# Conditioning vectors by column tiles: c stands in the array, and its matrix streams past

## The chip, the cores and the metric

The kernel runs on one core of one Trainium2 chip. The metric is the device time of one execution in microseconds (us), the median of three runs. TensorE is called PE below, VectorE DVE, ScalarE ACT, GpSimd POOL and the engine that issues most transfers SP. All data are float32 in HBM.

## The reference, cut to what matters

The whole program is three blocks on a sequence of 512 tokens with 1024 features: an even mixer, an odd mixer, and a block with four branches and a feed-forward part. The first two blocks are conditioned: from a vector c (for x) and a vector c_ctx (for a context of 256 tokens) come a shift, a scale and a gate per feature.

```python
sc, scc = silu(c), silu(c_ctx)                      # [1, 1024], [1024]
for l in range(2):
    shift, scale, gate = split(sc @ mod_w[l] + mod_b[l], 3)       # mod_w[l]: 1024 x 3072
    hx = rmsnorm(x, norm_g[l]) * (1 + scale) + shift
    if l == 0:
        shift_c, scale_c, _ = split(scc @ mod_w[0] + mod_b[0], 3)
        hc = rmsnorm(ctx, norm_g[0]) * (1 + scale_c) + shift_c
        _, h_ctx = rglru_branch(hc @ w_in[:, 3072:4096], p, 0)    # context: only the last state
        out_x = even_mixer(hx, h_ctx)
    else:
        out_x = odd_mixer(hx)
    x = x + gate * out_x
```

The even mixer gates u = va * sigmoid(vg), convolves it over 31 positions, runs eight heads of a linear recurrence in both directions, and multiplies both results by silu gates before the output product. What follows the odd mixer is not touched by the change in what it computes.

## The kernel before, in words

Features lie on the 128 partitions in 8 tiles, tokens along the free dimension. Weights come in 292 chunks of 128x1024 through a ring of four buffers. SP loads a chunk (L360), ACT rounds it to its high part (`hi`, L389), DVE subtracts to get the low part (`lo`, L816), and PE multiplies each 128x128 block in three products, high by high, high by low and low by high (`three`, L1436 to L1441). `ahead(...)` on ACT and on DVE converts the chunk three places further on; `ready(...)` on PE waits for DVE's part. Each engine runs its own instruction stream in order; semaphores join them. No planner is involved: the order of the code is the order of the queues.

The conditioning matrices are two times 24 tiles of 128 output features, each 1024 deep. The tiles 0 to 15 (shift and scale of block 0, for c and c_ctx) are needed before anything else: ACT's queue loads them into `mod0` in four transfers of 2 MB, PE makes of each a row of 2x512 (`mod_rows`, L1454: the two columns silu(c), silu(c_ctx) stand in the array as 128x2, the matrix streams past 128 columns at a time), ACT copies the rows out (L443, L449), and PE turns them into columns (`mod_columns`, L1462), to which DVE adds the bias (L869). Only then do the two norms begin (`norm_high`, `norm_low`).

The other 32 tiles (gate of block 0, all of block 1) go one at a time, 512 KB each, through two buffers `mraw` (POOL, L371 to L374), and PE does each with the matrix standing as 128x128 and two columns streaming past (`mod_chunk`, L1468 to L1472): eight float32 products of 128x2, straight into columns of bank 2. One chunk stands in each of the eight turns of the context loop (L1504), two in each of the eight turns of the x loop (L1520, L1525), four behind that loop (L1547), two before and two behind the sum of squares of the next norm (L1575 to L1581). DVE adds the biases once, behind the x loop (L1049 to L1051), and for the last four behind the norm (L1095).

A turn i of the context loop is on PE: xc (8 blocks of 256 columns), vg, va (8 blocks of 512 each), the mod chunk, gc (4 blocks of 256). ACT in its order (L488 to L501): convert a chunk, copy xc's result out (`xp`), wait for DVE's short convolution, round it (`u_hi`), convert, tanh of vg, convert two, then the gates out of gc's result (`head_gates`) and two square roots (`head_roots`). DVE (L984 to L997): the convolution, the gate product, the drive and two scans. A turn of the x loop has on PE xb, chunk, gb, chunk, ga, gx (4 blocks of 512) and dg (16 blocks of 512); ACT ends its turn with `yb_hi` (L526), which waits for DVE's scans of that turn; DVE carries also 15 taps of the long convolution (L1011).

Of the kernel before, what the change touches and what calls it, by code (L numbers as in the profile page):

```python
# [11 lines left out]
MOD_RING = 2  # L12
# [26 lines left out]
def vector_columns():  # L39
    at, cols = 0, {}  # L40
    for name, n in (
        ("c", NT), ("c_ctx", NT), ("norm_g", 2 * NT), ("mod_b", 2 * 3 * NT),
        ("conv_w", NT * CONV_K), ("conv_b", NT), ("ln_g", NT), ("ln_b", NT),
        ("sconv_w", NT * SCONV_K), ("sconv_b", NT), ("b_r", 2 * NT), ("b_i", 2 * NT), ("lam", 2 * NT),
        ("od_scale", 2 * NT), ("final_g", NT), ("norm1_g", NT), ("conv_a_w", 2 * SHORT_K),
        ("ssm_conv_w", 4 * SSM_K), ("ssm_conv_b", 4), ("dt_bias", NB * NH), ("a_log", NB * NH),
        ("ssm_d", 2), ("ssm_norm_g", 2), ("norm2_g", NT), ("final_g2", NT), ("w_dt", NT * NH),
    ):
        cols[name] = at
        at += n  # L50
    return cols, at
# [41 lines left out]
def bank_uses():  # L93
# [27 lines left out]
    "vec x ctx cst cst2 out hi lo mm mod_mm v a zero eps pad sil sp_z sp_e wdt rows cols rows_c x_sum x_sq fsum f_sq "  # L121
    "norm_t norm_hi norm_lo xp conv uhi ulo gread e2 mv sq thr scan sig uu "
    "ushi uslo tgt sgb sgat sga cpe csum yact ybhi yblo mod_v ymu usum usq yln ysil yga yhi yalo res xsq xsum "
    "lpad lcp dhi dsub dlo gsil gy gyhi gylo ores osq osum hsum "
# [3 lines left out]
    "wres wg whi wsq wsum wlo fg fsil fup fr fhi flo fres fsq fss fin"  # L128
# [40 lines left out]
def program(nc, wts, modw, vecs, consts, x_in, ctx_in, out):  # L169
# [41 lines left out]
    s_mraw = [ctx.enter_context(nc.semaphore(f"s_mraw{s}")) for s in range(MOD_RING)]  # L211
# [25 lines left out]
    mraw = p("mraw", MOD_RING * CW)  # L237
# [12 lines left out]
    tg = p("tg", T)  # L250
    mod0 = at("mod0", 16 * CW, o_sga)
# [6 lines left out]
    csil = small[:, 0:2 * NT]  # L258
# [12 lines left out]
    cs3 = csil.rearrange("p (k two) -> p k two", two=2)  # L271
# [66 lines left out]
    def mod_slot(n, o=0, w=CW):  # L338
        s = n % MOD_RING * CW
        return mraw[:, s + o:s + o + w]  # L340

# [36 lines left out]
    def act():  # L378
# [62 lines left out]
        for j in range(2):  # L441
            e.wait_ge(S["rows"], j + 1)
            fn(rows0[0:2, j * T:(j + 1) * T], bank(2 + j)[0:2, :], ACT.Copy).then_inc(S["rows_c"], 1)  # L443
# [3 lines left out]
        for j in range(2, 4):  # L447
            e.wait_ge(S["rows"], j + 1)
            fn(rows0[0:2, j * T:(j + 1) * T], bank(2 + j)[0:2, :], ACT.Copy).then_inc(S["rows_c"], 1)  # L449
# [37 lines left out]

        for i in range(NT):  # L488
            ahead("xc", i)
            product("xc", i)  # L490
            head_input(i, TC, 4)
            ahead("vg", i)
            product("vg", i)
            if i:
                e.wait_ge(S["uu"], i)
            fn(tg[:, :], bank(1), ACT.Tanh, scale=0.5).then_inc(S["sig"], 1)
            ahead("va", i)
            ahead("gc", i)
            product("gc", i)
            head_gates(i, TC, [bank(5, TC), bank(5, TC, TC), bank(6, TC), bank(6, TC, TC)])  # L500
            head_roots(i, TC)  # L501

        e.wait_ge(S["uu"], NT)
        for i in range(NT):
            ahead("xb", i)
            if i:
                product("dg", i - 1, 1)
# [18 lines left out]
            fn(tile(yb_hi, i), u[:, :], ACT.Copy).then_inc(S["ybhi"], 1)  # L526

# [279 lines left out]
    def dve():  # L807
# [64 lines left out]
        def bias_mod1(t0, t1, b):  # L872
            own.did(tt(third(modv1[:, t0:t1]), bank(b, 2 * (t1 - t0), 16 + 2 * t0).rearrange("p (k two) -> p k two", two=2)[:, :, 0:1],
                       third(cols("mod_b", t1 - t0, 24 + t0)), ALU.add))
# [21 lines left out]
        own.did(e.memset(eps_ln, 4e-5))  # L896
        e.memset(eps_sq, EPS * EPS).then_inc(S["eps"], 1)
# [101 lines left out]
        for i in range(NT):  # L999
# [14 lines left out]
            ahead("xb", i)  # L1014
            e.wait_ge(S["ushi"], i + 1)
# [33 lines left out]
        e.wait_ge(S["mod_mm"], 28)  # L1049
        bias_mod1(0, 20, 2)  # L1050
        bias_mod0(16, 24, 2).then_inc(S["mod_v"], 1)  # L1051
        own.wait()
# [42 lines left out]
        e.wait_ge(S["mod_mm"], 32)  # L1095
        bias_mod1(20, 24, BANK_OF[0])
# [56 lines left out]
        for f in range(NT):  # L1153
# [3 lines left out]
            stt(tile(X, f), bank(f % 2), modv1[:, 16 + f:17 + f], tile(X, f), ALU.mult, ALU.add).then_inc(S["ores"], 1)  # L1157
# [225 lines left out]
        for f in range(NT):  # L1383
            ahead("wo", f)
            product("wo", f)
            tt(tile(X, f), bank(f % 4), tile(X, f), ALU.add).then_inc(S["wres"], 1)
            e.wait_ge(S["wres"], f + 1)
            ts(xg[f % 2], tile(X, f), col("norm2_g", f), None, ALU.mult).then_inc(S["wg"], 1)
            if f:
                e.wait_ge(S["wsq"], f + 1)  # L1390
                if f > 1:
                    e.wait_ge(S["wsum"], f - 1)
                tt(s1[:, :], s1[:, :], sqa[:, :], ALU.add).then_inc(S["wsum"], 1)
# [19 lines left out]
        for f in range(NT):  # L1413
# [13 lines left out]
    def pe():  # L1427
# [63 lines left out]
        for i in range(NT):  # L1491
# [3 lines left out]
            blocks(bank(4, TC), c, hc_hi, hc_lo, w=TC, sem=S["norm_lo"] if i == 0 else None).then_inc(S["mm"], 1)  # L1495
            c = ready("vg", i)
# [7 lines left out]
            mod_chunk(i, bank(2, 2, 2 * i))  # L1504
# [10 lines left out]
        for i in range(NT):  # L1515
# [4 lines left out]
            mod_chunk(8 + 2 * i, bank(2, 2, 16 + 4 * i))  # L1520
# [4 lines left out]
            mod_chunk(9 + 2 * i, bank(2, 2, 18 + 4 * i))  # L1525
# [21 lines left out]
        for n in range(24, 28):  # L1547
            mod_chunk(n, bank(2, 2, 2 * n))
# [3 lines left out]
        def yb(f):  # L1552
# [3 lines left out]
            if f == 5:  # L1556
                e.wait_ge(S["mod_v"], 1)
# [265 lines left out]
        e.wait_ge(S["wsum"], NT - 1)  # L1823
# [9 lines left out]
        for f in range(NT):  # L1833
            for n, k0, nk in ((0, 0, 8), (1, 8, 8), (2, 16, FFN_TILES - 16)):
# [42 lines left out]
def lay_out(a):  # L1877
# [55 lines left out]
    for f, q in enumerate(tiles_of(a["w_o_2"][0])):  # L1933
# [5 lines left out]
    modw = np.concatenate([tiles_of(a["mod_w"][0]), tiles_of(a["mod_w"][1])])  # L1939
# [14 lines left out]
        "w_dt": wdt.reshape(NT, P, NH).transpose(1, 0, 2).reshape(P, NT * NH),  # L1954
    }
# [20 lines left out]
```

## Time and profile before

| | |
|---|---|
| median of 3 runs | 1827.26 us (1826.8 to 1828.82) |
| the profiled execution | 1828.44 us, its span 1827.1 us |
| mean granted PE clock | 0.976 |
| busy share of the span | PE 96%, PE weight load 77%, DVE 58%, ACT 42%, POOL 1% |
| matmul records of `mod_chunk` (L1471) | 512, busy 66.7 us |
| matmul records of `mod_rows` (L1459) | 256, busy 31.7 us |

A float32 product shows as two matmul records. Ends of matmul records are modelled, so the distance between two starts is the better measure of what a product costs. "Idle before" with an arrow names what ended a wait. A granted clock of 1.00 is 2.4 GHz, 0.50 is 1.2 GHz.

### The profile page before, as it was taken

The page shows a single profiled execution, that of the slowest core. Times are in us where ns is not written, and L with a number is a line of the kernel's source. Part 1 is how long each engine was busy: PE and PEld are TensorE (multiplying, and loading weights), DVE is VectorE, ACT ScalarE, POOL GpSimd, SP SyncE. Part 2 cuts the span into 40 slices and gives each one's busy share as a digit, 9 for nine tenths or more (in the row PEclk, how much of TensorE's full clock was granted, in tenths as well). Part 3 has the DMA queues.
Part 4 walks back from the last instruction along what each step waited for, and adds up shares of the span by engine and source line. Part 5 has one row for each costly group of instructions (what it writes and reads, how often), then busy time and mean ns, then how long its engine had stood idle before and what let it go on. Part 6 is the DMA issues. An engine that isn't in the chain of part 4 may idle for free.

```text
span 1827.1 us, 19870 instructions
## 1 busy us (share of the span) xinstructions
PE 1749.3 (96%) x8054; PEld 1411.2 (77%) x8054; DVE 1059.6 (58%) x1450; ACT 758.7 (42%) x1028; POOL 18.9 (1%) x39
## 2 busy tenths in 40 slices
PE   6899999999999999999889998999989999999996
PEld 4688888888778788888677865776778788888885
DVE  4766799899775756663455353444546644444333
ACT  3587654654442433333333544433433332322221
POOL 0000000000000000000000000000000000000000
PEclk9999999999898999999999998999999999999998
DMA  7344433333323232223222121222122222323321
GB/s 313 118 169 141 159 116 125 129 116 127 120 90 102 81 103 93 92 93 104 91 70 84 55 69 46 67 72 69 65 75 92 92 93 93 102 95 103 101 96 46
DMA packets 49963, 185.81 MB, mean 102 GB/s; under 512 B 5392, under 2 KB 5392, under 8 KB 49616
## 3 DMA queue, kind: packets, MB, share of 16 engines
q1 hardware_dynamic: 42624, 155.21, 25.2%
q0 software_dynamic: 4848, 17.80, 3.0%
q10 hardware_dynamic: 2400, 11.53, 1.6%
q8 instruction: 64, 1.05, 0.2%
q14 instruction: 27, 0.22, 0.0%
HBM read 182.42 MB, written 2.10 MB: 101 GB/s over the span
## 4 chain that ended last, share of the span: by engine, by line
PE 84%; DVE 7%; ACT 6%; issue 2%; ACTq 1%; DMA 0%; DVEq 0%
PE banks L1439 25%; PE banks L1441 24%; PE banks L1440 24%; PE banks L1471 2%; PE banks L1703 2%; ACT w_hi L389 1%; PE banks L1459 1%; PE banks L1452 1%; PE banks L1725 1%; PE banks L1747 1%; PE banks L1793 1%; DVE w_lo L816 1%; DVE u L950 1%; ACTq L415 1%; DVE h_lo L889 1%
## 5 line engine op out<-in xcount | busy, mean ns | idle before, releaser
L1439 PE MATMUL banks<-h_hi,w_hi 128*128 128x512 f32 x1408 | 559.3, 397 | 10.5 <-DVE h_lo L825 5.0
L1441 PE MATMUL banks<-h_hi,w_lo 128*128 128x512 f32 x1408 | 551.8, 392 | 0.0
L1440 PE MATMUL banks<-h_lo,w_hi 128*128 128x512 f32 x1408 | 551.4, 392 | 0.0
L816 DVE TENSOR_TENSOR w_lo<-raw,w_hi 128x1024 fp32r<-128x1024 f32 x292 | 355.4, 1223 | 290.1 <-ACT w_hi L389 289.8
L389 ACT ACTIVATE w_hi<-raw 128x1024 fp32r<-128x1024 f32 x292 | 304.2, 1051 | 153.9 <-PE banks L1441 142.5
L1439 PEld LDWEIGHTS banks<-h_hi,w_hi 128*128 128x128 f32 x1408 | 265.9, 189 | 79.1 <-issue 13.5
L1441 PEld LDWEIGHTS banks<-h_hi,w_lo 128*128 128x128 f32 x1408 | 266.2, 189 | 56.8
L1440 PEld LDWEIGHTS banks<-h_lo,w_hi 128*128 128x128 f32 x1408 | 266.5, 189 | 53.9 <-issue 0.7
L1011 DVE SCALAR_TENSOR_TENSOR U<-U,vec 128x512 f32<-128x512 f32 x112 | 83.3, 744 | 0.0
L1439 PE MATMUL banks<-y_hi,w_hi 128*128 128x512 f32 x192 | 76.9, 400 | 5.6 <-ACT gs L689 5.5
L1441 PE MATMUL banks<-y_hi,w_lo 128*128 128x512 f32 x192 | 75.7, 394 | 0.0
L1471 PEld LDWEIGHTS banks<-small,mraw 128*128 128x128 f32 x512 | 69.4, 213 | 7.7 <-DMA mraw<-modw 5.6
L1440 PE MATMUL banks<-y_lo,w_hi 128*128 128x512 f32 x192 | 75.3, 392 | 0.0
L1471 PE MATMUL banks<-small,mraw 128*128 128x2 f32 x512 | 66.7, 262 | 4.4 <-DMA mraw<-modw 4.4
L1439 PE MATMUL banks<-f_hi,w_hi 128*128 128x512 f32 x176 | 69.3, 394 | 0.0
L1441 PE MATMUL banks<-f_hi,w_lo 128*128 128x512 f32 x176 | 69.0, 392 | 0.0
L1440 PE MATMUL banks<-f_lo,w_hi 128*128 128x512 f32 x176 | 68.3, 388 | 0.0
L689 ACT ACTIVATE gs<-banks 128x512 f32<-128x512 f32 x32 | 19.1, 598 | 111.0 <-PE banks L1441 111.0
L1441 PE MATMUL banks<-us_hi,w_lo 128*128 128x512 f32 x128 | 50.4, 394 | 0.0
L1440 PE MATMUL banks<-us_lo,w_hi 128*128 128x512 f32 x128 | 50.4, 394 | 0.0
L1439 PE MATMUL banks<-us_hi,w_hi 128*128 128x512 f32 x128 | 50.4, 394 | 0.0
L1439 PEld LDWEIGHTS banks<-y_hi,w_hi 128*128 128x128 f32 x192 | 36.5, 190 | 15.6 <-issue 4.4
(349 smaller groups left out, 2283.9 us busy)
## 6 DMA issues: line engine op xcount, KB each, us to landing
raw<-weights SPq DMA_DIRECT2D x292, 512.0 KB, 3.2
mraw<-modw POOLq DMA_DIRECT2D x32, 512.0 KB, 4.0
mod<-modw ACTq DMA_DIRECT2D x4, 2048.0 KB, 23.1
X<-x_in ACTq DMA_DIRECT2D x1, 2048.0 KB, 13.5
out<-X SPq DMA_DIRECT2D x4, 512.0 KB, 2.7
ctx_x<-ctx_in ACTq DMA_DIRECT2D x1, 1024.0 KB, 19.8
cst<-consts POOLq DMA_DIRECT2D x1, 448.0 KB, 3.6
vec<-vecs POOLq DMA_DIRECT2D x1, 291.0 KB, 6.5
```

The costliest lines, as they stand in the source:

```text
L389: fn(slot(w_hi, c), slot(raw, c), ACT.Copy).then_inc(S["hi"], 1)
L415: e.dma_start(mod0[:, j * 4 * CW:(j + 1) * 4 * CW].rearrange("p (a n) -> p a n", a=4), modw[4 * j:4 * j + 4, :, :].rearrange("a p n -> p a ...
L689: fn(gs[j][:, :], bank(4 + j), ACT.Sigmoid).then_inc(free("mg", br, half, j), 1)
L816: tt(slot(w_lo, c), slot(raw, c), slot(w_hi, c).bitcast(F32), ALU.subtract).then_inc(S["lo"], 1)
L889: stt(tile(lo_t, j, w), tmps[j % 3][:, 0:w], shift(j), tile(hi_t, j, w).bitcast(F32), ALU.add, ALU.subtract).then_inc(S["norm_lo"], 1)
L950: m = stt(u[:, 0:w], xp[:, k:k + w], sw(k), u[:, 0:w], ALU.mult, ALU.add)
L1011: m = stt(acc, src, wk, acc, ALU.mult, ALU.add)
L1439: mm(o, wh, r_hi, start=start, stop=False)
L1440: mm(o, wh, r_lo, start=False, stop=False)
L1441: return mm(o, wl, r_hi, start=False, stop=stop)
L1471: last = mm(o, mod_slot(n, k * P, P), csil[:, 2 * k:2 * k + 2], start=k == 0, stop=k == KC - 1)
L1703: last = mm(banks[p0:p0 + HD, OUT * 512 + n * P:(OUT + 1) * 512], v[:, n * 256 + h * HD:n * 256 + (h + 1) * HD], blk(w, n), start=n == 0, ...
```

## The change

All conditioning products now hold the vectors in the array. The silu results stand in `cs` as eight tiles of 128x32, with c in the first and c_ctx in the second column of each and zeros in the rest. The matrix streams past 512 columns at a time. The eight tiles of one group of 512 outputs go in two halves of four; the four of a half write the four strips of 32 partitions of one bank. ("Halves spread one to each head" are these four.) So a bank holds four partial sums of c and four of c_ctx, on partitions 32q and 32q+1. ACT copies the whole bank (128x512) to SBUF, and PE adds the partial sums while it turns the row into columns, by four products with a two-column selector `pick`.

For the late tiles a unit is one half: 1 MB of the matrix in one buffer `mraw`, 16 units, one in each turn of both loops. Each second turn (n = 2, 4, ..., 16) has `mod_turn` on PE, `mod_copy` on ACT and `mod_bias` on DVE for the group that was finished the turn before. The chunks behind the loop and around the norm are gone.

```diff
+        def mod_half(b, half, src, a):
+            for q in range(4):
+                last = mm(bank(b)[32 * q:32 * q + 32, :], cs[:, (4 * half + q) * 32:(4 * half + q + 1) * 32],
+                          src[:, a + q * T:a + (q + 1) * T], start=half == 0, stop=half == 1)
+            return last
         def mod_rows(j):
             e.wait_ge(s_mod0[j], 16)
-            for t in range(4):
-                for k in range(KC):
-                    w = mod0[:, (4 * j + t) * CW + k * P:(4 * j + t) * CW + (k + 1) * P]
-                    last = mm(bank(2 + j)[0:2, t * P:(t + 1) * P], csil[:, 2 * k:2 * k + 2], w, start=k == 0, stop=k == KC - 1)
-            last.then_inc(S["rows"], 1)
+            mod_half(2 + j, 0, mod0, 2 * j * MOD_W)
+            mod_half(2 + j, 1, mod0, (2 * j + 1) * MOD_W).then_inc(S["rows"], 1)
...
-                last = e.transpose(bank(6, 2, 2 * t), rows0[0:2, t * P:(t + 1) * P], ident[0:2, 0:2])
+                last = mm(bank(6, 2, 2 * t), rows0[:, t * P:(t + 1) * P], pick, start=True, stop=True)
...
-        def mod_chunk(n, o):
-            e.wait_ge(s_mraw[n % MOD_RING], 16 * (n // MOD_RING + 1))
-            for k in range(KC):
-                last = mm(o, mod_slot(n, k * P, P), csil[:, 2 * k:2 * k + 2], start=k == 0, stop=k == KC - 1)
-            last.then_inc(S["mod_mm"], 1)
+        def mod_unit(n):
+            e.wait_ge(s_mraw, 16 * (n + 1))
+            if n % 2 == 0 and n:
+                e.wait_ge(S["mod_b"], n // 2)
+            mod_half(2, n % 2, mraw, 0).then_inc(S["mrow"] if n % 2 else S["mod_mm"], 1)
+        def mod_turn(n):
+            if n % 2 == 0 and n:
+                e.wait_ge(S["mrow_c"], n // 2)
+                for t in range(4):
+                    last = mm(bank(2, 2, 2 * t), mrow[:, t * P:(t + 1) * P], pick, start=True, stop=True)
+                last.then_inc(S["mcol"], 1)
...
 # PE, context loop:  xc ... then
+            mod_turn(i)
             c = ready("vg", i)
...
-            mod_chunk(i, bank(2, 2, 2 * i))
+            mod_unit(i)
             c = ready("gc", i)
 # PE, x loop:  xb ... then
-            mod_chunk(8 + 2 * i, bank(2, 2, 16 + 4 * i))
+            mod_turn(NT + i)
             c = ready("gb", i)
...
-            mod_chunk(9 + 2 * i, bank(2, 2, 18 + 4 * i))
+            mod_unit(NT + i)
 # ACT
+        def mod_copy(n):
+            if n % 2 == 0 and n:
+                e.wait_ge(S["mrow"], n // 2)
+                fn(mrow[:, :], bank(2), ACT.Copy).then_inc(S["mrow_c"], 1)
         for i in range(NT):
             ahead("xc", i)
+            mod_copy(i)
             product("xc", i)
...
             ahead("xb", i)
+            mod_copy(NT + i)
             if i:
                 product("dg", i - 1, 1)
 # DVE
             ahead("xc", i)
+            mod_bias(i)
             head_input(i, TC, lambda: None)
...
             ahead("xb", i)
+            mod_bias(NT + i)
             e.wait_ge(S["ushi"], i + 1)
 # POOL
-        for n in range(32):
-            if n >= MOD_RING:
-                e.wait_ge(S["mod_mm"], n - MOD_RING + 1)
-            e.dma_start(mod_slot(n), modw[16 + n, :, :]).then_inc(s_mraw[n % MOD_RING], 16)
+        for n in range(16):
+            if n:
+                e.wait_ge(S["mod_mm" if n % 2 else "mrow"], (n + 1) // 2)
+            e.dma_start(mraw[:, :], modw[8 + n, :, :]).then_inc(s_mraw, 16)
```

`mod_turn`, `mod_copy` and `mod_bias` are also called once with 2 * NT behind the x loop. The matrix is laid out anew in HBM, so that each of its transfers has runs of 8 KB per partition instead of 4 KB; `cs` is zeroed by a small memset on DVE at the start, the scratch of POOL's transfers is halved, and later parts of the kernel use shared semaphores (`res`, `xsq`, `xsum`) where each had its own, with the same waits.

## Rows read from the trace of the kernel before

**Rows 1.** Windows: length, busy PE, PEld, DVE, ACT, POOL, then PE's clock, DMA, GB/s.
```profile
104.00:121.00 17.00, 17.00 (x101) 15.08 (x101) 11.45 (x21) 12.73 (x22) 0.53 (x1) 1.00 0.46 155
241.00:276.00 35.00, 35.00 (x172) 29.27 (x172) 32.07 (x44) 19.31 (x26) 1.44 (x3) 1.00 0.37 120
```
**Rows 2.** Timeline of PE, context loop: start us, duration us, engine, line, operation.
```profile
110.19 1.84 PE L1471 MATMUL banks<-small,mraw 128*128 128x2 f32 x16
111.90 0.36 PE L1439 MATMUL banks<-u_hi,w_hi 128*128 128x256 f32 x1
...
116.25 0.40 PE L1439 MATMUL banks<-h_hi,w_hi 128*128 128x512 f32 x1
...
127.19 1.84 PE L1471 MATMUL banks<-small,mraw 128*128 128x2 f32 x16
```
**Rows 3.** Timeline of ACT, context loop.
```profile
104.05 0.37 ACT L460 ACTIVATE xp<-banks 128x256 f32<-128x256 f32 x1
108.62 0.42 ACT L464 ACTIVATE u_hi<-u 128x256 fp32r<-128x256 f32 x1 [4.21 <-DVE u L950]
...
113.70 0.46 ACT L474 ACTIVATE tr<-banks,small 128x256 f32<-128x256 f32 x1
...
121.08 0.36 ACT L460 ACTIVATE xp<-banks 128x256 f32<-128x256 f32 x1
```
**Rows 4.** Timeline of PE, x loop.
```profile
239.50 1.84 PE L1471 MATMUL banks<-small,mraw 128*128 128x2 f32 x16
...
273.48 1.84 PE L1471 MATMUL banks<-small,mraw 128*128 128x2 f32 x16
```
**Rows 5.** Timeline of ACT, x loop.
```profile
244.09 0.64 ACT L526 ACTIVATE yb_hi<-u 128x512 fp32r<-128x512 f32 x1 [10.01 <-DVE u L1040]
...
245.58 0.64 ACT L508 ACTIVATE us_hi<-U 128x542 fp32r<-128x542 f32 x1
...
257.59 0.69 ACT L474 ACTIVATE tr<-banks,small 128x512 f32<-128x512 f32 x1
...
483.13 0.63 ACT L526 ACTIVATE yb_hi<-u 128x512 fp32r<-128x512 f32 x1 [9.66 <-DVE u L1040]
```
**Rows 6.** Busy time by windows, where PE's clock falls and where it rises.
```profile
474.50:475.00 0.50, 0.50 (x5) 0.50 (x6) 0.40 (x2) 0.00 (x0) 0.36 (x1) 0.79 0.91 336
...
593.80:597.75 3.95, 3.95 (x11) 2.54 (x10) 3.95 (x7) 2.17 (x3) 0.00 (x0) 0.51 0.00 0
```
**Rows 7.** Timeline of PE, end of the x loop and next norm.
```profile
471.96 0.40 PE L1441 MATMUL banks<-us_hi,w_lo 128*128 128x512 f32 x1
...
481.04 6.99 PE L1471 MATMUL banks<-small,mraw 128*128 128x2 f32 x32 [4.40 <-DMA mraw<-modw]
487.89 2.05 PE L1452 MATMUL banks<-csum,cst 128*128 128x512 f32 x2
...
585.16 2.05 PE L1452 MATMUL banks<-s,cst 128*128 128x512 f32 x2
```
**Rows 8.** Timeline of PE, start.
```profile
14.17 15.70 PE L1459 MATMUL banks<-mod,small 128*2 128x128 f32 x128 [14.17 <-ACT small L424]
29.80 1.12 PE L1452 MATMUL banks<-tg,cst 128*128 128x512 f32 x2
31.60 7.15 PE L1459 MATMUL banks<-mod,small 128*2 128x128 f32 x64 [0.68 <-DMA mod<-modw]
...
40.06 0.70 PE L1452 MATMUL banks<-tg,cst 128*128 128x256 f32 x2 [1.31 <-DVE tg L857]
```
**Rows 9.** Timeline of DVE, start and before the second norm.
```profile
19.55 5.46 DVE L857 TENSOR_TENSOR tg<-tg,aa 128x512 f32<-128x512 f32 x7
...
51.20 0.26 DVE L869 TENSOR_TENSOR small<-banks,vec 128x16 f32<-128x16 f32 x2 [4.61 <-PE banks L1465]
...
582.76 0.69 DVE L1090 TENSOR_TENSOR s<-s,s 128x512 f32<-128x512 f32 x1 [0.70 <-ACT s L553]
```
**Rows 10.** Landing times of the four transfers into `mod0`.
```profile
DMA to landing us min/median/max: 9.0/23.1/34.4
```

More of the change, by code:

```diff
@@ L11 @@
 NB = T // P
-MOD_RING = 2
+MOD_W = 4 * T
 RING = 4
@@ L120 @@
 SEMS = (
-    "vec x ctx cst cst2 out hi lo mm mod_mm v a zero eps pad sil sp_z sp_e wdt rows cols rows_c x_sum x_sq fsum f_sq "
+    "vec x ctx cst cst2 out hi lo mm mod_mm v a zero eps pad sil sp_z sp_e wdt rows cols rows_c mrow mrow_c mcol mod_b x_sum x_sq fsum f_sq "
     "norm_t norm_hi norm_lo xp conv uhi ulo gread e2 mv sq thr scan sig uu "
     "ushi uslo tgt sgb sgat sga cpe csum yact ybhi yblo mod_v ymu usum usq yln ysil yga yhi yalo res xsq xsum "
-    "lpad lcp dhi dsub dlo gsil gy gyhi gylo ores osq osum hsum "
+    "lpad lcp dhi dsub dlo gsil gy gyhi gylo osq osum hsum "
     "bk4 bk5 bk6 bk7 ya_hi ya_lo yb_hi yb_lo yc_hi yc_lo yd_hi yd_lo ctap cact dtm dts dte dta "
@@ L210, in program @@
     s_mod0 = [ctx.enter_context(nc.semaphore(f"s_mod0_{j}")) for j in range(4)]
-    s_mraw = [ctx.enter_context(nc.semaphore(f"s_mraw{s}")) for s in range(MOD_RING)]
+    s_mraw = ctx.enter_context(nc.semaphore("s_mraw"))
     def tile(t, f, w=T, stride=None, o=0):
@@ L250, in program @@
     tg = p("tg", T)
+    cs = p("cs", 32 * NT)
+    mrow = p("mrow", T)
     mod0 = at("mod0", 16 * CW, o_sga)
@@ L270, in program @@
     cb2, gn, nsp8 = small[:, 354:362], small[:, 362:370], small[:, 370:386]
-    cs3 = csil.rearrange("p (k two) -> p k two", two=2)
+    cs3 = cs[:, :].rearrange("p (k m) -> p k m", m=32)
+    pick = cols("pick", 2)
     mv0 = modv0.rearrange("p (k two) -> p k two", two=2)
@@ L442, in act @@
             e.wait_ge(S["rows"], j + 1)
-            fn(rows0[0:2, j * T:(j + 1) * T], bank(2 + j)[0:2, :], ACT.Copy).then_inc(S["rows_c"], 1)
+            fn(tile(rows0, j), bank(2 + j), ACT.Copy).then_inc(S["rows_c"], 1)
         root(2, rstd_c[:, 0:TC], 1, eps_rms, D, TC)
@@ L448, in act @@
             e.wait_ge(S["rows"], j + 1)
-            fn(rows0[0:2, j * T:(j + 1) * T], bank(2 + j)[0:2, :], ACT.Copy).then_inc(S["rows_c"], 1)
+            fn(tile(rows0, j), bank(2 + j), ACT.Copy).then_inc(S["rows_c"], 1)
         norm_high(0, TC, hc_hi, lambda k: modv0[:, 2 * k + 1:2 * k + 2], n_t)
@@ L870, in bias_mod0, with mod_bias @@
             return m
-        def bias_mod1(t0, t1, b):
-            own.did(tt(third(modv1[:, t0:t1]), bank(b, 2 * (t1 - t0), 16 + 2 * t0).rearrange("p (k two) -> p k two", two=2)[:, :, 0:1],
-                       third(cols("mod_b", t1 - t0, 24 + t0)), ALU.add))
+        def mod_bias(n):
+            if n % 2 == 0 and n:
+                g = n // 2 - 1
+                e.wait_ge(S["mcol"], g + 1)
+                dst = modv0[:, 32 + 8 * g:40 + 8 * g:2] if g < 2 else modv1[:, 4 * (g - 2):4 * (g - 1)]
+                tt(third(dst), bank(2, 8).rearrange("p (k two) -> p k two", two=2)[:, :, 0:1],
+                   third(cols("mod_b", 4, 16 + 4 * g)), ALU.add).then_inc(S["mod_b"], 1)
         def norm_low(q, src, w, r, gain, shift, hi_t, lo_t, tmps):
@@ L896, in dve @@
         own.did(e.memset(eps_ln, 4e-5))
+        own.did(e.memset(cs[:, :], 0.0))
+        own.wait()
         e.memset(eps_sq, EPS * EPS).then_inc(S["eps"], 1)
@@ L1046, in dve @@
             low(tile(yb_lo, i), u[:, :], tile(yb_hi, i)).then_inc(S["yblo"], 1)
[L1049 to L1052, printed above, removed]
+        mod_bias(2 * NT)
+        e.wait_ge(S["mod_b"], 8)
         own.did(stt(g1, modv1[:, 8:16], 1.0, cols("norm_g", NT, NT), ALU.add, ALU.mult))
@@ L1156, in dve @@
             product("od", f, 1)
-            stt(tile(X, f), bank(f % 2), modv1[:, 16 + f:17 + f], tile(X, f), ALU.mult, ALU.add).then_inc(S["ores"], 1)
+            stt(tile(X, f), bank(f % 2), modv1[:, 16 + f:17 + f], tile(X, f), ALU.mult, ALU.add).then_inc(S["res"], 1)
             if f:
@@ L1544, in pe @@
                 last.then_inc(S["mm"], 1)
-        for n in range(24, 28):
-            mod_chunk(n, bank(2, 2, 2 * n))
+        mod_turn(2 * NT)
         e.wait_ge(S["csum"], NT)
@@ L1938, in lay_out @@
     assert weights.shape == (N_CHUNKS, P, CW), weights.shape
-    modw = np.concatenate([tiles_of(a["mod_w"][0]), tiles_of(a["mod_w"][1])])
+    modw = np.concatenate([a["mod_w"][n].reshape(2, 4, P, 6, T).transpose(3, 0, 2, 1, 4).reshape(12, P, MOD_W) for n in range(2)])
+    pick = np.zeros((P, 2), np.float32)
+    pick[::32, 0] = pick[1::32, 1] = 1
     f = lambda v: np.asarray(v).reshape(-1, P).T
```

70 lines of the change are left out of this document (31 added, 39 removed).

## The prediction

> **What bounds the kernel now.** The page puts 96% of the span on PE, but that is an average, so I read one turn of each loop that the change touches: the windows first, then the timelines of PE and of ACT side by side, then the few places where PE's clock falls.
>
> In the windows [rows 1] PE is busy for all of 17 us of a context turn and all of 35 us of the x loop, while DVE has 11.45 and 32.07 and ACT 12.73 and 19.31. That looks as if PE alone bound both loops. The timelines say otherwise. On PE, one context turn goes from the mod chunk at 110.19 to the next at 127.19, 17.00 us [rows 2]. On ACT, one turn goes from `xp` at 104.05 to `xp` at 121.08, 17.03 us [rows 3]. Inside it ACT waits once, 4.21 us for DVE's convolution; it never waits for PE. So ACT and DVE form a cycle of their own (gates, roots, scans, convolution, `u_hi`, tanh, gates) that takes 17.03 us whatever PE does. In the x loop PE's turn is 273.48 - 239.50 = 33.98 us [rows 4], ACT's is (483.13 - 244.09) / 7 = 34.15 us [rows 5]; the 10 us that ACT waits there end at DVE. Both loops are bound twice, and PE time taken out of them gives back nothing.
>
> Second, PE runs ahead of ACT. In the context turn gc begins at 111.90 and xc follows at once, so xc ends at 116.25 [rows 2]; ACT takes its result at 121.08 [rows 3], 4.8 us later, and PE is long in vg by then. In the x loop PE has finished xb at 239.50 [rows 4], while ACT gets to `yb_hi` of the turn before at 244.09 [rows 5]. Before, no work of PE between xc and vg, or between xb and gb, needs ACT at that spot.
>
> **The change, part by part.** Sums are made against the profiled 1828.44 us (span 1827.1, 1.3 around it); the median of 1827.26 lies 1.2 below, and I take that off at the end.
>
> *The products.* A chunk costs 111.90 - 110.19 = 1.71 us for 8 products, 0.214 each [rows 2], so 32 chunks are 54.7 us. A unit has 4 products of 128x32 with 512 streaming columns, each in two passes. A pass of 128 columns costs 15.70 / 128 = 0.123 us [rows 8]; a lone 512-column product of two passes ends after 1.12, of which the last record's tail is overlap [rows 8], and a one-pass 512-column product costs 10.94 / 48 = 0.228 in vg and va [rows 2], so a float32 pass costs about 0.43 to 0.45. No row shows two strips of the array working at once. The bounds: one behind the other 8 x 0.43 = 3.4 us; all four at once 2 x 0.43 plus little, 0.95. I take 2.15: products start in order, so strip q+1 can start only once the second pass of strip q has started, and this overlaps one pass of each neighbour (5 x 0.43). A turn of `mod_turn` is 4 products of the form of the old chunk, 4 x 0.214 = 0.86.
>
> The Trainium skill's page "TensorE: Matmul & The Clock Gate", Part 3, gives 2.38 times for three column strips with 512 columns; an estimate by it would put a unit at 3.4 / 2.38 = 1.4 us, inside the bounds. The Trainium skill's "TensorEngine Tiling (Array Packing)", Key Properties, also says that changing the tiling mode drains TensorE, which speaks against a unit between full-array products; no row here shows such a switch, and an estimated 0.2 us each would add some 3 us in the turns where PE decides. Neither is in the sum.
>
> *The wait of `mod_turn` in the context loop (i = 2, 4, 6): the main term.* PE waits between xc and vg for ACT's copy, and ACT's copy stands behind gates and roots of turn i-1. Count from G, ACT's start of the gates (113.70), which follows the start of gc by 1.80 [rows 2, 3]. PE is through xc at G + 2.55. ACT is at the copy's place, where `xp` is now, at 121.08 = G + 7.38 [rows 3]; the copy of 128x512 takes 0.6 (between `xp`, 0.37 for 256 columns, and `us_hi`, 0.64 for 542 [rows 3, 5]). So PE resumes at G + 8.1 after 5.5 us idle. Then turn 0.86, vg and va 10.94, unit 2.15, gc to gates 1.80: next gates at G + 23.8 instead of G + 17.03, so +6.8.
> The idle time also costs clock. Dense products ended at 471.96 and the small chunk products began [rows 7]; in 474.50:475.00 the granted clock is 0.79, it falls there to 1.2 GHz [rows 6]. The chunks then cost 6.99 / 16 = 0.43 per product [rows 7], double. When dense work returned at 593.80 it ran at 0.51 for 3.95 us [rows 6]: 2.0 us lost. After 5.5 us idle I expect the same: turn 0.86 longer, vg 2.0 longer, +2.9. Together +9.7, three times: **+29**. Queued behind the waiting `mod_turn` are vg, va, the unit and gc, and ACT's next gates wait for gc, so all of it lands on the cycle. DVE's `mod_bias` waits for the turn too, but its convolution then has slack.
>
> *Odd context turns.* PE needs 2.9 (xc) + 10.94 + 2.15 + 1.45 (gc; gc and xc are 4.35 of 12 and 24 equal products [rows 2]) = 17.4 against the cycle's 17.03: +0.4, four times, **+1.6**. The first turn: unit for chunk +0.4, and its 1 MB may land a little late, **+0.9** together.
>
> *The x loop.* Turn 8 (i = 0) comes after the join of the two loops, where ACT is about as far as PE: turn, unit and a wait for two chunks, **+0.7**. For i = 2, 4, 6 count from A, the start of `yb_hi` (244.09): ACT reaches the copy at 245.58 = A + 1.5, ends at 2.1; PE, which had xb done at 239.50, resumes at A + 2.2. Turn 0.86, gb 5.46, unit 2.15, ga 5.46, gx 12 x 0.228 = 2.73, 0.5 to ACT: gates at A + 19.3 where they are now at 257.59 = A + 13.5 [rows 4, 5]. +5.8, and the clock again +2.9 (the idle stretch is nearer 7 us). Three times 8.7: **+26**. Odd turns: PE needs less than 34.15 and nothing is gained.
>
> *Behind the x loop.* Before, DVE and ACT are done at about 484, but the last chunks run cold until 487.89 (with 4.40 of waiting for their transfer) and only then the sum of `csum` [rows 5, 7]. After: ACT's copy until 484.3, turn cold 1.7, sum at 486.0: **-1.9**. Before the second norm the sum of squares is ready at 583.45 [rows 9], but chunks 28, 29 hold PE until 585.16 and leave it cold, 2.05 instead of 1.12 [rows 7, 8]. After it starts at once and warm: **-2.5**. Chunks 30 and 31 lie under the norm and are worth nothing.
>
> *The start.* The first two groups now take 15.70 us from 14.17 and hold the sum of squares until 29.80, although DVE has it ready at 25.0 [rows 8, 9]. After, a group is 9 x 0.43 = 3.9 us. The transfers land at 9.0 to 34.4 us after issue, the middle two 23.1 on average [rows 10], the third ends a wait at 31.60 [rows 8] and so the second lands near 19.5: groups 0 and 1 end at 23.5, the sum runs at 25.0, 4.8 earlier, and DVE's reciprocal and context squares (they release the sum at 40.06 now [rows 8]) at 35.2. Group 2: from 31.6, half cold after the idle time, to 37.4; sum and 8 selector products to 39.8; group 3 to 43.7; copy, columns, bias at 45.6 instead of 51.20 [rows 9]: **-5.6**. All four strips at once would give -9.2, none -0.7. The larger runs of the transfers, the memset and the smaller scratch I put at 0, under the wait for the same bytes; DVE idles there.
>
> The renamed semaphores keep each wait: 0.
>
> Sum: -5.6 + 0.9 + 1.6 + 29 + 0.7 + 26 - 1.9 - 2.5 = +48. 1828.4 + 48 - 1.2 = **1875 us**.
>
> **The rivals.**
> - *A, the stalls, but strips all at once (unit 0.95).* Even turns +8.5 and +7.5, odd 0, start -9: 25 + 22 - 9 - 4 = +34, 1861. For: no row says the two passes must go in pairs. The clock holding in the stalls would take off another 17: 1844.
> - *B, the stalls, and strips one behind the other (unit 3.4).* Odd context turns 2.9 + 10.94 + 3.4 + 1.45 = 18.7, +1.7 each; even +10.9 and +10; start -0.7: +7 + 33 + 30 + 3 - 5 = +68, 1895.
> - *C, faster: PE's own work decides.* If ACT reached the copy before PE ended xc and xb, there would be no stall, and PE's work would go from 54.7 to 16 x 2.15 + 8 x 0.86 = 41.3 us: -13, with the start -6: 1808. It decides where the copy ends within 2.9 us of gc's end; the rows say 8 (context), and ACT gets to `yb_hi` 4.6 us after PE ended xb. Against it, too, is that ACT's 34.15 us has no wait for PE to lose.
> - *D, the stalls are there and smaller, hidden in slack that I overlook,* with the gains at both ends as computed: about 1828.
>
> **How the numbers follow.** Forecast with unit near 2.15: 0.50, own range 1858 (clock holds) to 1888. A 0.22, B 0.18, C 0.06, D 0.04. The range takes A and B in nearly whole: 1843 to 1899. A difference of 0.2% (3.7 us) is about what can be told from none. Faster 0.07, within 0.03, slower 0.90.
>
> **What would show it.** In the profile after: PE waits at the selector products of `mod_turn` for ACT's copy, 3 times some 5.5 us and 3 times some 7, with a granted clock of 0.50 behind them; the distance between ACT's gates 17 and 26 us in turn in the context loop, 34 and 43 in the x loop; a unit's first to next product's start 0.95, 2.15 or 3.4 us; the bias at the start near 45.6 us. The prediction is wrong if PE has no wait at these products, or if ACT's gates still come every 17 us.

## The result and the profile after

The changed kernel takes 1865.8 us (median of 4 runs, 1864.7 to 1868.6) against 1828.0 us for the kernel before, measured beside it (4 runs): ratio 1.0207, interval 1.019 to 1.0225. It is 2.1% slower. The forecast was 1875 with a range from 1843 to 1899.

| | before | after |
|---|---|---|
| span of the profiled execution | 1827.1 us | 1865.1 us |
| PE busy | 1749.3 us | 1720.8 us |
| mean granted PE clock | 0.976 | 0.955 |
| DVE, ACT busy | 1059.6, 758.7 us | 1061.2, 764.1 us |

PE has 28.5 us less to do and the kernel takes 38 us more. The waits show where first. Here is the group of the selector products of `mod_turn` from the page of the changed kernel (busy us, mean ns, then idle time before them and what ended it):

```profile
L1496 PE MATMUL banks<-vec,mrow 128*128 128x2 f32 x64 | 14.0, 341 | 52.1 <-ACT mrow L490 52.1
```

The timeline of PE in the changed kernel shows a unit and its successor, a turn in the context loop, and the three in the x loop:

```profile
69.21 1.06 PE L1470 MATMUL banks<-mraw,cs 128*32 128x512 f32 x8
70.21 0.39 PE L1452 MATMUL banks<-u_hi,w_hi 128*128 128x256 f32 x1
...
97.42 1.87 PE L1496 MATMUL banks<-vec,mrow 128*128 128x2 f32 x8 [6.29 <-ACT mrow L490]
...
298.65 1.87 PE L1496 MATMUL banks<-vec,mrow 128*128 128x2 f32 x8 [7.38 <-ACT mrow L490]
...
374.44 1.86 PE L1496 MATMUL banks<-vec,mrow 128*128 128x2 f32 x8 [7.43 <-ACT mrow L490]
...
449.91 1.87 PE L1496 MATMUL banks<-vec,mrow 128*128 128x2 f32 x8 [7.38 <-ACT mrow L490]
```

Two things are to be seen. PE waits 5.9 to 6.3 us in each even turn of the context loop and 7.4 in each of the x loop for `mrow`, the copy: 40 of the 52.1 us. (The other 12 are the turn behind the x loop, where PE waits for the end of that loop anyway.) And a unit of four products, eight records, is followed 1.00 us after its start by the next product. What the waits do to the cycle of ACT and DVE is in ACT's timeline of the changed kernel; it answers to [rows 3]:

```profile
89.42 0.46 ACT L472 ACTIVATE tr<-banks,small 128x256 f32<-128x256 f32 x1
...
96.79 0.58 ACT L490 ACTIVATE mrow<-banks 128x512 f32<-128x512 f32 x1
97.27 0.37 ACT L458 ACTIVATE xp<-banks 128x256 f32<-128x256 f32 x1
...
114.83 0.48 ACT L472 ACTIVATE tr<-banks,small 128x256 f32<-128x256 f32 x1 [1.50 <-PE banks L1454]
...
131.88 0.47 ACT L472 ACTIVATE tr<-banks,small 128x256 f32<-128x256 f32 x1
```

From gates to gates an even turn takes 114.83 - 89.42 = 25.4 us, the next, odd one 17.05. The copy begins 7.37 us after the gates. In the x loop ACT's `yb_hi` answers to [rows 5]:

```profile
262.39 0.63 ACT L532 ACTIVATE yb_hi<-u 128x512 fp32r<-128x512 f32 x1 [9.65 <-DVE u L1057]
...
296.54 0.63 ACT L532 ACTIVATE yb_hi<-u 128x512 fp32r<-128x512 f32 x1 [9.65 <-DVE u L1057]
...
338.17 0.63 ACT L532 ACTIVATE yb_hi<-u 128x512 fp32r<-128x512 f32 x1 [9.65 <-DVE u L1057]
...
372.32 0.63 ACT L532 ACTIVATE yb_hi<-u 128x512 fp32r<-128x512 f32 x1 [9.65 <-DVE u L1057]
```

34.15, 41.63, 34.15 us: even turns are 7.5 longer, odd ones as before. The clock around a wait is in the windows of the changed kernel (columns as in [rows 1]):

```profile
90.00:91.00 1.00, 1.00 (x10) 0.92 (x8) 1.00 (x2) 1.00 (x3) 0.00 (x0) 1.00 1.05 438
...
96.00:97.00 1.00, 0.00 (x0) 0.00 (x0) 0.86 (x3) 1.00 (x2) 0.00 (x0) 0.65 0.00 0
97.00:99.00 2.00, 1.58 (x8) 1.58 (x8) 1.93 (x5) 0.64 (x2) 0.00 (x0) 0.50 0.00 0
99.00:103.00 4.00, 4.00 (x11) 3.23 (x11) 2.89 (x8) 1.54 (x3) 0.00 (x0) 0.50 0.40 131
103.00:104.00 1.00, 1.00 (x5) 0.77 (x5) 1.00 (x1) 1.00 (x1) 0.00 (x0) 0.93 0.07 16
```

PE, at 2.4 GHz before the wait (1.00), does the turn and four us of vg at 1.2 GHz (0.50).

At the start, the changed kernel's timelines of PE and of ACT's queue:

```profile
10.45 3.64 PE L1470 MATMUL banks<-mod,cs 128*32 128x512 f32 x16 [10.45 <-DMA mod<-modw]
20.42 3.64 PE L1470 MATMUL banks<-mod,cs 128*32 128x512 f32 x16 [6.34 <-DMA mod<-modw]
23.99 1.43 PE L1465 MATMUL banks<-tg,cst 128*128 128x512 f32 x2
...
2.91 1.25 ACTq L413 DMA_DIRECT2D mod<-modw  x2
4.25 1.28 ACT L421 ACT_TABLE_LOAD   x1 [4.25 <-issue]
```

The same points of both traces, subtracted, give the ledger. G is the start of ACT's gates in a context turn, A that of `yb_hi` in an x turn.

| point | before | after | difference | forecast for the step | measured |
|---|---|---|---|---|---|
| bias of the first tiles (DVE) | 51.20 | 44.11 | -7.1 | -5.6 | -7.1 |
| G of turn 0 | 79.61 | 72.38 | -7.2 | +0.9 | -0.1 |
| G of turn 7 | 198.88 | 217.44 | +18.6 | +29 and +1.6 | +25.8 |
| A of turn 0 | 244.09 | 262.39 | +18.3 | +0.7 | -0.3 |
| A of turn 7 | 483.13 | 523.07 | +39.9 | +26 | +21.6 |
| mean of `csum` (DVE) | 489.98 | 528.06 | +38.1 | -1.9 | -1.9 |
| reciprocal of the second norm | 587.97 | 624.07 | +36.1 | -2.5 | -2.0 |
| span | 1827.1 | 1865.1 | +38.0 | 0 | +1.9 |

Each column is one trace. The bias of the first tiles scatters: in the seven traces with the changed start and its long runs it stands at 43.4 to 45.2 us. The last row's 1.9 us comes from code that the change left alone, and is of the size of the spread between runs; I give it no cause.

### The profile page after: what moved, and what is told of

The parts are those of the page before. It is cut to its first block, busy times and chain, and to the rows that moved or that the text cites. A ratio compares the mean times of both kernels' runs of the same rounds, so it can differ in the third digit from the quotient of the medians.

```text
span 1865.1 us, 18881 instructions
## 1 busy us (share of the span) xinstructions
PE 1720.8 (92%) x7558; PEld 1355.3 (73%) x7558; DVE 1061.2 (57%) x1455; ACT 764.1 (41%) x1036; POOL 10.4 (1%) x23
## 4 chain that ended last, share of the span: by engine, by line
PE 76%; DVE 12%; ACT 8%; issue 3%; DMA 1%; ACTq 0%; DVEq 0%
PE banks L1452 23%; PE banks L1454 22%; PE banks L1453 22%; DVE U L1027 2%; PE banks L1723 2%; ACT w_hi L387 1%; DVE w_lo L824 1%; DMA mod<-modw 1%; ACT aa L477 1%; ACT tr L479 1%; PE banks L1465 1%; DVE ti L985 1%; PE banks L1496 1%; PE banks L1470 1%; PE banks L1745 1%
## 5 line engine op out<-in xcount | busy, mean ns | idle before, releaser
L1452 PE MATMUL banks<-h_hi,w_hi 128*128 128x512 f32 x1408 | 566.1, 402 | 18.5 <-DVE h_lo L902 9.6
L1452 PEld LDWEIGHTS banks<-h_hi,w_hi 128*128 128x128 f32 x1408 | 269.8, 192 | 96.9 <-issue 27.5
L1453 PEld LDWEIGHTS banks<-h_lo,w_hi 128*128 128x128 f32 x1408 | 270.4, 192 | 55.0 <-issue 0.7
L1496 PE MATMUL banks<-vec,mrow 128*128 128x2 f32 x64 | 14.0, 341 | 52.1 <-ACT mrow L490 52.1
L1496 PEld LDWEIGHTS banks<-vec,mrow 128*128 128x128 f32 x64 | 13.5, 310 | 54.5 <-ACT mrow L490 54.5
## 6 DMA issues: line engine op xcount, KB each, us to landing
mod<-modw ACTq DMA_DIRECT2D x4, 2048.0 KB, 22.5
```

Of the source, the lines that this page charges most:

```text
L1452: mm(o, wh, r_hi, start=start, stop=False)
L1453: mm(o, wh, r_lo, start=False, stop=False)
L1496: last = mm(bank(2, 2, 2 * t), mrow[:, t * P:(t + 1) * P], pick, start=True, stop=True)
```

## The experiments

Theory 1 is that of the forecast: the loss is PE's wait in `mod_turn` for a copy that stands late in ACT's queue; both loops are held by a cycle of ACT and DVE, so the wait lengthens it and PE time saved elsewhere gives nothing back; the wait costs the clock as well. The rivals are that the new kind of product is what costs (2), and that PE's own work sets the loops (3).

**The cycle itself.** The kernel before, with PE relieved of most of the chunks' products in the loops and nothing else changed:

```diff
-            for k in range(KC):
-                last = mm(o, mod_slot(n, k * P, P), csil[:, 2 * k:2 * k + 2], start=k == 0, stop=k == KC - 1)
+            nk = 1 if n < 24 else KC
+            for k in range(nk):
+                last = mm(o, mod_slot(n, k * P, P), csil[:, 2 * k:2 * k + 2], start=k == 0, stop=k == nk - 1)
```

> The kernel before with 7 of the 8 products left out in each of the 24 mod chunks of the two loops (the conditioning values of those tiles are then partial sums); the chunks behind the loops are whole. It takes 1.5 us of PE from each chunk, 36 us in all, and adds no wait. Theory 1 (ACT and DVE form a cycle of 17.03 and 34.15 us that PE does not set): 0 to 3 us less, 1825 to 1828. Rival 3 (PE's work sets the loops): about 1792.

1825.4 us against 1828.3, ratio 0.9981 (0.997 to 0.9991). Of an estimated 36 us taken from PE (24 times 7 products of 0.214), 3 came back. ACT's timeline of this kernel:

```profile
97.28 0.46 ACT L474 ACTIVATE tr<-banks,small 128x256 f32<-128x256 f32 x1
...
114.31 0.47 ACT L474 ACTIVATE tr<-banks,small 128x256 f32<-128x256 f32 x1
...
244.36 0.63 ACT L526 ACTIVATE yb_hi<-u 128x512 fp32r<-128x512 f32 x1 [10.01 <-DVE u L1040]
...
278.50 0.63 ACT L526 ACTIVATE yb_hi<-u 128x512 fp32r<-128x512 f32 x1 [9.65 <-DVE u L1040]
```

17.03 and 34.14 us, the same as with the chunks whole [rows 3, 5]. The last `yb_hi` starts at 483.40 here and at 483.13 before [rows 5], so what came back did so behind the loops. Rival 3 falls.

**The clock.** The changed kernel, with PE kept busy while it would wait:

```diff
+            if i % 2 == 0 and i:
+                for _ in range(24):
+                    mm(bank(3), h_hi[:, 0:P], h_hi[:, 0:T], start=True, stop=True)
             mod_turn(i)
...
+            if i % 2 == 0 and i:
+                e.wait_ge(S["gread"], NT + i)
+                for _ in range(30):
+                    mm(bank(4), h_hi[:, 0:P], h_hi[:, 0:T], start=True, stop=True)
             mod_turn(NT + i)
```

> The changed kernel, mod_turn where it is, but in the six turns that wait PE first does products nobody reads: 24 of 512 columns (5.5 us) in the context loop, 30 (6.8 us) in the x loop, so that it is busy while it would idle. Theory 1 prices a stall as two parts, the wait (5.7 and 4.6 us) and the clock behind it (2.9 us each): the clock stays at 1.00 and 6 x 2.9 = 17 us go away, about 1849. If the clock costs nothing beyond the wait: 1866 or a little more. If the clock were the whole loss: about 1820.

1848.5 us, ratio 1.0111 (1.0093 to 1.013): 17 us less than the changed kernel (1865.8), as expected. Timeline of PE, then two windows behind a turn:

```profile
91.47 5.63 PE L1523 MATMUL banks<-h_hi 128*128 128x512 f32 x24
97.92 1.05 PE L1496 MATMUL banks<-vec,mrow 128*128 128x2 f32 x8 [0.82 <-ACT mrow L490]
...
97.00:104.00 7.00, 6.18 (x32) 5.18 (x32) 5.71 (x13) 3.18 (x6) 0.00 (x0) 1.00 0.23 77
300.00:307.00 7.00, 7.00 (x32) 5.72 (x32) 4.64 (x6) 4.05 (x5) 0.42 (x1) 1.00 0.72 267
```

The granted clock stays 1.00, the turn's products take 1.05 instead of 1.87, and the first even context turn is 22.75 us instead of 25.4. The six even turns are 2.3 to 3.6 us shorter each. Products that nobody reads make this kernel faster. The rest, 20 us above the kernel before, is the wait itself less the gains.

**The price of a unit.** The four products of a unit one behind the other in one strip (the rest of `mrow` is zeroed once):

```diff
-            mod_half(2, n % 2, mraw, 0).then_inc(S["mrow"] if n % 2 else S["mod_mm"], 1)
+            for q in range(4):
+                last = mm(bank(2)[0:32, :], cs[:, (4 * (n % 2) + q) * 32:(4 * (n % 2) + q + 1) * 32],
+                          mraw[:, q * T:(q + 1) * T], start=n % 2 == 0 and q == 0, stop=n % 2 == 1 and q == 3)
+            last.then_inc(S["mrow"] if n % 2 else S["mod_mm"], 1)
...
-                fn(mrow[:, :], bank(2), ACT.Copy).then_inc(S["mrow_c"], 1)
+                fn(mrow[0:32, :], bank(2)[0:32, :], ACT.Copy).then_inc(S["mrow_c"], 1)
```

> The changed kernel with the four products of a unit all writing the first strip of 32 partitions, one behind the other, instead of one strip each; ACT copies those 32 partitions; the start keeps its four strips. Theory 1 with the strips at work together in the changed kernel (a unit then takes 1.0 us): a unit becomes 3.4 us, so +2.4 in each of the six waiting turns, +1.7 in each odd context turn (2.9 + 10.9 + 3.4 + 1.45 = 18.7 against 17.03) and +2 at the join: about 1889. If strips gave nothing: 1866.

1896.5 us, ratio 1.0379 (1.0361 to 1.0396), 31 us more than the changed kernel, where 23 were expected. Most of the other 8 us lie before the first gates (75.54 against 72.38, for which I had expected nothing) and at the join of the two loops (4 us where I had put 2). PE's and ACT's timelines:

```profile
89.16 3.62 PE L1491 MATMUL banks<-mraw,cs 128*32 128x512 f32 x8
...
75.54 0.47 ACT L472 ACTIVATE tr<-banks,small 128x256 f32<-128x256 f32 x1 [1.99 <-PE banks L1455]
94.44 0.47 ACT L472 ACTIVATE tr<-banks,small 128x256 f32<-128x256 f32 x1 [1.77 <-PE banks L1455]
```

3.62 against 1.06: the four strips do work at once in the changed kernel, both passes of each product included. And now PE decides the odd turns too: 18.9 us from gates to gates, with ACT waiting for PE.

**The start alone.** The kernel before with the changed first sixteen tiles (strips, long runs, selector products, the halved scratch), all later chunks as before:

```diff
-                        modw[4 * j:4 * j + 4, :, :].rearrange("a p n -> p a n")).then_inc(s_mod0[j], 16)
+                        modw0[2 * j:2 * j + 2, :, :].rearrange("a p n -> p a n")).then_inc(s_mod0[j], 16)
...
-            for t in range(4):
-                for k in range(KC):
+            for half in range(2):
+                for q in range(4):
+                    a = (2 * j + half) * MOD_W + q * T
+                    last = mm(bank(2 + j)[32 * q:32 * q + 32, :], cs[:, (4 * half + q) * 32:(4 * half + q + 1) * 32],
+                              mod0[:, a:a + T], start=half == 0, stop=half == 1)
```

> The kernel before with the changed start alone: strips and 8 KB runs for the first sixteen tiles, selector products for their columns; all later chunks as before. Theory 1: the start is worth 7.1 us and nothing of it is given back in the loops, about 1820. If the gain were swallowed by the first norm or the first context turns: 1825 to 1828.

1817.6 us, ratio 0.995 (0.9934 to 0.9966). That is 6 to 12 us less than before; its bias stands at 44.78 us of its trace, 6.4 before [rows 9], and its last `yb_hi` at 476.32, 6.8 before [rows 5]. The loops swallow nothing.

**The runs of the transfers.** The changed kernel with 4 KB runs again in the first four transfers:

```diff
-            e.dma_start(mod0[:, j * 2 * MOD_W:(j + 1) * 2 * MOD_W].rearrange("p (a n) -> p a n", a=2),
-                        modw[2 * j:2 * j + 2, :, :].rearrange("a p n -> p a n")).then_inc(s_mod0[j], 16)
+            e.dma_start(mod0[:, j * 4 * CW:(j + 1) * 4 * CW].rearrange("p (a n) -> p a n", a=4),
+                        modw0[4 * j:4 * j + 4, :, :].rearrange("a p n -> p a n")).then_inc(s_mod0[j], 16)
```

> The changed kernel with the first sixteen tiles' matrix laid out in runs of 4 KB per partition again, so each of ACT's four transfers has 512 runs instead of 256; all else as changed. ACT was held 8.5 us by its last such transfer before and 1.25 us by the last two after. If the number of runs is what held ACT: it is held again, silu and the sum of squares come later by up to 5 us, and the time rises by 1 to 3 us, 1867 to 1869. If not: 1866 and ACT free at 4.3 us.

1868.8 us, ratio 1.0227 (1.0211 to 1.0242), 3 us more than the changed kernel by the medians. Timelines of ACT's queue, of PE and of DVE in this kernel:

```profile
2.85 9.55 ACTq L413 DMA_DIRECT2D mod<-modw  x2
12.50 1.28 ACT L421 ACT_TABLE_LOAD   x1 [12.50 <-issue]
...
14.16 3.47 PE L1470 MATMUL banks<-mod,cs 128*32 128x512 f32 x16 [14.16 <-ACT cs L422]
...
19.54 5.46 DVE L865 TENSOR_TENSOR tg<-tg,aa 128x512 f32<-128x512 f32 x7
...
46.54 0.26 DVE L877 TENSOR_TENSOR small<-banks,vec 128x16 f32<-128x16 f32 x2 [3.67 <-PE banks L1482]
```

The same two lines in the changed kernel, and ACT's queue in the kernel before:

```profile
16.77 5.47 DVE L865 TENSOR_TENSOR tg<-tg,aa 128x512 f32<-128x512 f32 x7 [1.77 <-ACT aa L432]
...
44.11 0.26 DVE L877 TENSOR_TENSOR small<-banks,vec 128x16 f32<-128x16 f32 x2 [2.50 <-PE banks L1482]
...
3.12 9.31 ACTq L415 DMA_DIRECT2D mod<-modw  x2
```

With the bytes the same and the runs twice as many, ACT issues until 12.4 us instead of 4.2. Silu and a small exponential stand behind that on ACT, DVE waits for the exponential, and DVE's sum of the squares begins at 19.54 instead of 16.77. The bytes come later too: the last of the four transfers lands 33.6 us after its issue, against 32.0 to 33.1 in the seven traces with long runs. The bias comes at 46.54, and in those seven at 43.4 to 45.2. So the longer runs gain something at the bias, 1.4 to 3.2 us; how much of it is ACT's queue and how much the landing is not shown. In the total the intervals overlap, and the medians alone would not prove 3 us.

**The wait taken away.** The changed kernel with `mod_turn` moved to where the copy is done: behind vg, and behind ga (the unit then behind gx); the bias moves with it. First the context loop alone:

```diff
             blocks(bank(4, TC), c, hc_hi, hc_lo, w=TC, ...)
-            mod_turn(i)
             c = ready("vg", i)
...
+            mod_turn(i)
             c = ready("va", i)
 # DVE
             ahead("xc", i)
-            mod_bias(i)
             head_input(i, TC, lambda: None)
             ahead("vg", i)
             ahead("va", i)
+            mod_bias(i)
```

> The changed kernel with mod_turn moved behind vg in the context loop only; the x loop stays as changed. Theory 1: the three long context turns (25.4, 26.3, 25.2 us) fall to 17.03, 25.8 us less, about 1840. If the two loops shared one lost amount, the x loop would grow as the context loop shrinks and the time would stay near 1860.

1853.5 us, ratio 1.0131 (1.0116 to 1.0146): 12 us less, where 26 were expected. The even turns take 21.9, 20.4 and 22.5 us, not 17.03; the reason is the same as in the next kernel. Then both loops:

```diff
 # PE, x loop
             blocks(bank(0), c, h_hi, h_lo).then_inc(S["mm"], 1)
-            mod_turn(NT + i)
             c = ready("gb", i)
...
-            mod_unit(NT + i)
             c = ready("ga", i)
...
+            mod_turn(NT + i)
             c = ready("gx", i)
...
             last.then_inc(S["mm"], 1)
+            mod_unit(NT + i)
 # DVE
-            mod_bias(NT + i)
             e.wait_ge(S["ushi"], i + 1)
...
             stt(tile(sga, i), tile(sga, i), 1.0, bank(0), ALU.add, ALU.mult).then_inc(S["sga"], 1)
+            mod_bias(NT + i)
```

> The changed kernel with every mod_turn moved to where ACT's copy is long done: behind vg in the context loop (bias on DVE ahead of the wait for vg's tanh), and in the x loop behind ga (the unit behind gx, the bias behind the gate product). Same work, same units. Theory 1 (the loss is the wait of mod_turn for ACT's copy, three times in each loop, with the low clock behind it): the even turns fall back to 17.03 and 34.15 us, 47 us go away, about 1818, ten below the kernel before. Rival 2 (strips of 32 columns between full-array products, or the new copies and biases as such, are what costs): at most a few us change, 1860 to 1866.

1828.4 us, ratio 0.9999 (0.999 to 1.0009), where 1818 was expected. The x loop did nearly as expected, 240.5 us for seven turns against 260.7 in the changed kernel and 239.0 before. The context loop did not: timeline of PE, then of DVE, then of ACT in this kernel:

```profile
98.18 1.05 PE L1496 MATMUL banks<-vec,mrow 128*128 128x2 f32 x8 [0.81 <-ACT mrow L490]
107.83 1.33 PE L1470 MATMUL banks<-mraw,cs 128*32 128x512 f32 x8 [3.00 <-DVE small L886]
109.10 0.58 PE L1452 MATMUL banks<-u_hi,w_hi 128*128 128x256 f32 x1
...
106.39 1.23 DVE L824 TENSOR_TENSOR w_lo<-raw,w_hi 128x1024 fp32r<-128x1024 f32 x1 [1.63 <-ACT w_hi L387]
107.53 0.15 DVE L886 TENSOR_TENSOR small<-banks,vec 128x4 f32<-128x4 f32 x1
...
112.06 0.47 ACT L472 ACTIVATE tr<-banks,small 128x256 f32<-128x256 f32 x1 [4.76 <-PE banks L1454]
```

The turn has lost its wait, but the unit now has one of its own. It overwrites the bank that the bias is read from, and I had put the bias behind two chunk conversions for which DVE waits for ACT. PE stood 3.00 us for a 0.15 us addition, and gc behind it ran at half clock (0.50 granted from 109 to 110 us, and 0.58 for a record that takes 0.39 after the unit at 69.21 of the changed kernel). The even turns are 21.9, 22.5 and 21.9 us. So the bias goes directly behind the convolution:

```diff
             ahead("xc", i)
             head_input(i, TC, lambda: None)
+            mod_bias(i)
             ahead("vg", i)
             ahead("va", i)
-            mod_bias(i)
```

> As e1 (mod_turn behind vg and behind ga), but in the context loop DVE adds the bias right behind its convolution instead of behind the two chunk conversions that follow. In e1 PE waited 3.0 us in each even context turn for that bias ahead of the unit, and ran gc at half clock behind it; ACT's gates came 21.9, 22.5 and 21.9 us apart. Theory 1, extended: any wait of PE between xc and gc lands on the cycle, whoever it waits for. With the bias done before va ends, the even turns fall to 17.0 us, 15 us less than e1: 1814, 0.7% faster than the kernel before. If the rest of e1 was the work of the added products: still 1825 to 1829.

1815.6 us, ratio 0.9936 (0.9923 to 0.9948). ACT's timeline of this kernel:

```profile
88.69 0.46 ACT L472 ACTIVATE tr<-banks,small 128x256 f32<-128x256 f32 x1
...
105.98 0.48 ACT L472 ACTIVATE tr<-banks,small 128x256 f32<-128x256 f32 x1 [0.15 <-PE banks L1454]
...
123.03 0.46 ACT L472 ACTIVATE tr<-banks,small 128x256 f32<-128x256 f32 x1
```

17.29 and 17.05 us. With the same products, copies and biases as the changed kernel, only in another order, the 50 us are gone, and the kernel beats the one before by 0.6%. Rival 2 falls. Its interval overlaps that of the start alone, so most of its gain is the start's; what the late units add cannot be told from nothing.

## Why the prediction was right, and where a step was off

**What bounds the loops: right.** It rested on ACT having no wait for PE in a turn [rows 3], with PE's turn of 17.00 no longer than ACT's 17.03. The cut chunks show it directly.

**The wait of `mod_turn`: right, place and size.** The copy begins 7.37 us behind the gates (forecast 7.38), PE waits 5.9 to 6.3 and 7.4 us (5.5 and near 7), and the waits recur three times in each loop. Each even turn was forecast 9.7 and 8.7 us longer; they are 8.4, 9.3, 8.1 and 7.5, 7.2, 7.0, on average 8.6 and 7.2. Most of the difference is the next step.

**The unit: the mis-sized term.** I took 2.15 us, arguing that strip q+1 can start only once the second pass of strip q has. It is 1.00 us, about rival A's price of 0.95: no strip waits for the passes of another. The reason I gave for 2.15 was wrong, and the forecast stood because the unit is a small part of a turn. With 1.00 in the same sums the even turns are +8.6 and +7.6, and the odd context turns get PE time of 16.3 us and no +0.4, which is what the trace has. The Trainium skill's "TensorE: Matmul & The Clock Gate", Part 3, has 2.38 times for three strips; here four gave 3.62 / 1.06 = 3.4 times, so the page's claim of concurrency holds for float32 as well. The Trainium skill's "TensorEngine Tiling (Array Packing)", Key Properties, says that a change of the tiling mode drains TensorE, which spoke against the change; in the trace this is at most some 0.15 us behind a unit (two passes of 0.43, and the next product starts at 1.00) and some 0.1 us ahead of it.

**The clock: right.** 2.9 us for each wait was taken from the cold chunks and the cold stretch behind the second norm [rows 6, 7]; keeping PE busy gave 17 us over six waits, 2.9 each.

**The start: right in direction, two errors in it.** I priced a group at 3.9 us with strips in pairs at full clock. It took 3.64 with all strips at once and, in the second and third group, a granted clock of 0.50, behind idle times of 6.34 and 3.91 us for their transfers. Two wrong reasons met, so that this price came out near is luck. (The view grants 1.00 to the first group, which took the same 3.64; that stays open.) The other error is the longer runs of the transfers, which I put at 0 "under the wait for the same bytes" and with "DVE idles there". They are worth 1.4 to 3.2 us at the bias: ACT is free 8 us earlier and DVE, which had waited for it, can begin its sum, and the third group's wait for its transfer ends at 29.33, where I had taken 31.6 from the kernel before. The row to look at was ACT's queue (3.12 9.31), beside the landing times.

**Behind the loop** -1.9 came as forecast. Before the second norm it was -2.0 instead of -2.5, because PE idles 2.2 us ahead of the sum and does part of it at the low clock (1.73 us against 1.12; the granted clock is 0.50 from 622.5 us).

**The sum:** errors of both signs met. The forecast of +48 came out as +38. The unit took 6 x 1.15 + 1.6 = 8.5 us from it, the first turns of the two loops (+0.9 and +0.7, measured near 0) 2, the start 1.5, and 1.9 came in unaccounted. The bare mechanism of C (faster by PE's relief) had its deciding point named, the copy ending within 2.9 us of gc's end; it ended 9.2 us behind it (97.37 against 88.12).

## What to carry to other kernels

Where a step that one engine did alone is split over three (product, copy, second product), look in the trace for the moment when each queue reaches its part, not for what the parts cost: here the parts saved 28 us of PE and their order cost 50. An engine that runs ahead of the others pays for every hand-over placed in its lead; put the part that waits one block later than the part it waits for, and check each wait that the move creates, as the bias ahead of the unit. And an engine that is 100% busy need not be the bound: follow the other engines' cycle once around, and see if it has any wait for the busy one.

## What the runs showed of the hardware that I had not expected

Four float32 products of 128x32 with 512 columns, on four strips of the array, take 1.00 us to the start of the next full-array product; on one strip 3.62 us. A float32 product shows as two records, its two passes, and these overlapped across strips too.

Four transfers of 2 MB with 512 runs of 4 KB held ACT's queue until 12.4 us; with 256 runs of 8 KB it was free at 4.2 us. The last of them landed 33.6 us after its issue with the short runs, 33.1 with the long ones (32.0 to 33.1 in seven traces).

PE's granted clock fell from 1.00 to 0.50 within the wait of 6.29 us (0.65 in its last whole microsecond) and was back at 0.93 only in the window from 103 us, after four us of dense products at 0.50. In the kernel before it fell, too, while PE was 100% busy with products of two columns, 0.79 in 474.50:475.00 [rows 6], behind dense work until 472.19:

```profile
472.19 4.45 PE L1471 MATMUL banks<-small,mraw 128*128 128x2 f32 x32
```

Keeping the clock at 1.00 with products that nobody reads was worth 17 us in six waits.
